# Residual add of the first output product moved to VectorE, with other orders in the first units and the tail

**Trace summary.** One profiled execution on the slowest core, in us unless ns is written; L12 is line 12 of the kernel. 1 busy time (PEld: TensorE's weight loads), 2 busy tenths in 40 slices (PEclk: granted clock), 3 DMA queues, 4 the chain that ended last, 5 costly groups with the idle time before them and its releaser, 6 DMA issues.

```text
span 2580.3 us, 39983 instructions
## 1 busy us (share of the span) xinstructions
PE 2468.9 (96%) x14168; PEld 2259.7 (88%) x14168; DVE 1532.0 (59%) x2946; ACT 1170.2 (45%) x2671; POOL 894.1 (35%) x824
## 2 busy tenths in 40 slices
PE   6999999999999879999999999999999999899997
PEld 5999999999987667777999999998888899788885
DVE  7999778867734333211454554434665665788884
ACT  5777776766655432100101001003665566666662
POOL 4667566644322201111222222323222222243333
PEclk9999999999999989999999999999999999899999
DMA  5354544444555453872445455456686565544541
GB/s 196 132 177 141 202 166 148 152 164 166 188 176 169 156 169 125 255 215 105 113 101 125 115 112 128 102 142 206 227 285 231 181 206 189 182 144 161 174 144 66
DMA packets 274344, 421.60 MB, mean 163 GB/s; under 512 B 78072, under 2 KB 192528, under 8 KB 267008
## 3 DMA queue, kind: packets, MB, share of 16 engines
q1 hardware_dynamic: 270048, 375.48, 47.1%
q10 hardware_dynamic: 4128, 44.00, 5.2%
HBM read 299.76 MB, written 163.68 MB: 180 GB/s over the span
## 4 chain that ended last, share of the span: by engine, by line
PE 57%; DMA 2%; DVE 2%; ACT 1%; SPq 1%; issue 1%; POOL 0%; ACTq 0%; DVEq 0%; POOLq 0%
PE p_pair L2381 13%; PE p_pair L1662 7%; PE p_pair L1663 7%; PE p_pair L1664 7%; PE p_pair L1626 4%; PE p_pair L1628 4%; PE p_pair L1627 4%; PE p_pair L2371 3%; PE p_tps L2351 2%; PE g_score L2343 1%; PE g_score L2344 1%; PE g_score L2342 1%; PE p_pair L2373 1%; DMA g_kv_raw<-scratch_kv_rows 1%; PE p_tps L2463 1%
## 5 line engine op out<-in xcount | busy, mean ns | idle before, releaser
L531 PE MATMUL a_pair<-a_t_hi,a_w_hi 128*128 128x342 f32 (+1 forms) x1288 | 415.7, 323 | 18.0 <-issue 11.6
L533 PE MATMUL a_pair<-a_t_hi,a_w_lo 128*128 128x342 f32 (+1 forms) x1288 | 415.2, 322 | 0.0
L532 PE MATMUL a_pair<-a_t_lo,a_w_hi 128*128 128x342 f32 (+1 forms) x1288 | 414.4, 322 | 0.0
L1662 PE MATMUL p_pair<-p_ht_hi,p_q_hi 128*128 128x416 f32 (+1 forms) x960 | 335.9, 350 | 0.4 <-DVE p_turned L1796 0.4
L1663 PE MATMUL p_pair<-p_ht_lo,p_q_hi 128*128 128x416 f32 (+1 forms) x960 | 335.7, 350 | 0.0
L1664 PE MATMUL p_pair<-p_ht_hi,p_q_lo 128*128 128x416 f32 (+1 forms) x960 | 334.4, 348 | 0.0
L1855 POOL TENSOR_TENSOR p_q_out<-p_q_out,p_turned 128x416 f32<-128x416 f32 (+1 forms) x120 | 142.1, 1199 | 397.3 <-DVE p_turned L1796 327.4
L531 PEld LDWEIGHTS a_pair<-a_t_hi,a_w_hi 128*128 128x128 f32 x1288 | 245.9, 191 | 21.5 <-issue 21.0
L1794 DVE TENSOR_TENSOR p_q_out<-p_pair,p_table 128x416 f32<-128x416 f32 (+1 forms) x120 | 93.0, 775 | 284.9 <-PE p_pair L1664 147.6
L532 PEld LDWEIGHTS a_pair<-a_t_lo,a_w_hi 128*128 128x128 f32 x1288 | 245.4, 190 | 0.0
L533 PEld LDWEIGHTS a_pair<-a_t_hi,a_w_lo 128*128 128x128 f32 x1288 | 245.0, 190 | 0.0
(11 more groups left out here) (256 smaller groups left out, 6134.7 us busy)
## 6 DMA issues: line engine op xcount, KB each, us to landing
a_w_raw<-a_w_in SPq DMA_DIRECT2D x48, 1024.0 KB, 4.9
out_cache_kv_g_sample<-cache_kv_g ACTq DMA_DIRECT2D x40, 684.0 KB, 4.5
p_table<-rope_columns SPq DMA_DIRECT2D x60, 416.0 KB, 3.2
scratch_q_tiles<-p_q_out SPq DMA_DIRECT2D x48, 512.0 KB, 5.7
g_q_raw<-scratch_q_tiles SPq DMA_DIRECT2D x48, 512.0 KB, 4.8
scratch_partial<-g_parts SPq DMA_DIRECT2D x32, 520.0 KB, 5.3
g_parts<-scratch_partial SPq DMA_DIRECT2D x32, 520.0 KB, 4.9
g_rows_hi<-scratch_ht_tiles SPq DMA_DIRECT2D x29, 512.0 KB, 5.8
```

The lines of the kernel that those rows point to most:

```text
L531: nc.tensor.matmul(out, hi[:, k, :], th, start=k == 0, stop=False)
L532: nc.tensor.matmul(out, hi[:, k, :], tl, start=False, stop=False)
L533: last = nc.tensor.matmul(out, lo[:, k, :], th, start=False, stop=k == KH - 1)
L1662: nc.tensor.matmul(out, hi, ht_hi[:, k, cols], start=(k == 0), stop=False)
```

**Old kernel.**

| what | value |
|---|---|
| time, median of 3 runs (lowest to highest) | 2580.22 us (2577.77 to 2580.47) |
| the profiled execution: own time / span | 2582.08 us / 2580.3 us |
| busy: PE / DVE / ACT / POOL | 2468.9 / 1532.0 / 1170.2 / 894.1 us |
| mean granted TensorE clock | 0.983 of full speed |
| first square of a token chunk on VectorE, GpSimd idle | 1.59 us |
| TensorE waiting in the first output product for y remainders (690 to 935 us) | 10.8 us, 7 times |
| job 15, first 24 products after the wait / three products later at full clock | 6.92 us / 0.23 us apart each |
| last store issued / end of the span | 2576.09 / 2580.3 us |

**Computes.**

```python
def conv_layer(x, past, g_pre, w_in, w_conv, w_out, g_post):
    b_gate, c_gate, u_in, z = jnp.split(rms_norm(x, g_pre) @ w_in, 4, axis=-1)
    u = c_gate * u_in
    up = jnp.concatenate([past.astype(u.dtype), u], axis=1)
    y = b_gate * causal_short_conv(up, w_conv, T)
    out = (y * jax.nn.silu(z)) @ w_out            # the first output product
    return x + rms_norm(out, g_post), up[:, -(CONV_W - 1):]
...
k_p, v_p = shared_kv(hp, kv_norm, w_kv, pos_p)
q, z = b_queries(rms_norm(hp, b_norm_pre[j]), b_w_in[j], pos_p)
res = [band_attn_prompt(q[:, :, g], k_p[:, :, g], v_p[:, :, g], WINDOWS[g], DILATIONS[g]) for g in range(N_GROUPS)]
hp = hp + rms_norm(merge_groups(res, z, b_w_out[j]), b_norm_post[j])
```

**Modification.**

- First units: the squares of the third and fourth token chunk go from VectorE to ScalarE, ahead of the split of weight 2; ScalarE scales each chunk right after its square.
- Convolution: the shorter weight lead (`dip`) stays at the first pass boundary alone (units 15 and 16), not at the second.
- First output product: the residual add goes from GpSimd to VectorE, right after the scaling and ahead of the next y remainder; ScalarE's list of 17 tiles is written out instead of a loop.
- Tail: the final of job 13 comes after the remainders for job 15; the Newton steps of the last job run on VectorE; the last final and its store are cut into two halves of columns.

```diff
         def dip(n, j):
             u = n % UNITS
-            return 2 * (n > 0 and (u == UNITS - 1 and n < TOTAL - 1 and j > 0 or u == 0))
+            return 2 * (n == UNITS - 1 and j > 0 or n == UNITS)
...
             def add_squares(p, c):
                 pool.wait_ge(s_sq, 4 * p + c + 1)
-                if p == 0 and c == 3:
-                    pool.wait_ge(s_t[2], 2)
...
             finish(TOTAL - 1)
-            after.adds(pool)
...
             def square_tokens(p, c):
                 kh, k2 = divmod(c, 2)
                 act.wait_ge(s_x[c], 16 * (p + 1))
+                if p == 0:
+                    if c == 3:
+                        act.wait_ge(s_total, 1)
+                    dst = t1[:].rearrange("p k n -> p (k n)").rearrange("p (a n) -> p a n", a=2) if c == 2 else squared
+                    nc.scalar.activation(dst[:] if c == 3 else dst, x[:, kh, 2 * k2:2 * k2 + 2, :],
+                                         ACT.Square).then_inc(s_sq, 1)
+                    return
...
             weight_hi(1)
+            square_tokens(0, 2)
+            scale(2)
+            square_tokens(0, 3)
+            scale(3)
+            for k in range(2):
+                token_hi(0, 2, k)
             weight_hi(2)
             for k in range(2):
-                scale(2 + k)
-                token_hi(0, 2, k)
+                token_hi(0, 6, k)
             weight_hi(3)
-            for k in range(2):
-                token_hi(0, 6, k)
...
             for k in range(2):
                 token_lo(0, "b12", k)
-            square_tokens(2)
             weight_lo(1)
-            square_tokens(3)
...
-        with act.Fori(0, LOOPS) as i:
-            for u in range(2):
-                norms(2 * i + u, u, i)
-        for t in TAIL:
+        for t in range(NT + 1):
             norms(t, t % 2, t // 2, ahead=t + 2 <= NT)
...
     def low_and_norms(dve):
+        def add(t, u, i):
+            n = NS if isinstance(t, int) and t == NT else P
+            dve.wait_ge(s_x[u], 16 * i + 16)
+            dve.wait_ge(s_hstore[u], 16 + 16 * i)
+            dve.wait_ge(s_hnstore[u], 16 + 16 * i)
+            dve.wait_ge(s_normed, t + 1)
+            nc.vector.tensor_tensor(h_buf[u][0:n, :], x_buf[u][0:n, :], normed[0:n, :], ALU.add).then_inc(s_h, 1)
+
...
                                            op0=ALU.mult, op1=ALU.mult).then_inc(s_normed, 1)
+            add(t, u, i)
             if ahead:
                 y_low(dve, t + 2, u)
...
         def store_y(j):
             t, n, b = OUT_TILES[j], out_height(j), j % 2
+            if j == OUT_JOBS - 1:
+                for half in range(2):
+                    cols = slice(half * BANK, (half + 1) * BANK)
+                    sp.wait_ge(s_y, j + 1 + half)
+                    sp.dma_start(y_prompt[t * P:(t + 1) * P, cols], h_buf[b][:, cols]).then_inc(s_ystore[b], 16)
+                return
...
+    def newton_steps(engine, unit, j):        # the old GpSimd rstd(j), for either engine
...
-        final(IN_LOOP - 1)
         for j in range(IN_LOOP, OUT_JOBS):
             times_gain(j, 0)
             if j + 1 < OUT_JOBS:
                 for x in range(2):
                     gated_lo(j + 1, x)
+            if j == IN_LOOP:
+                final(IN_LOOP - 1)
             times_gain(j, 1)
             rstd_guess(j)
-            final(j)
+            if j + 1 < OUT_JOBS:
+                final(j)
+        newton_steps(dve, nc.vector, OUT_JOBS - 1)
+        for half in range(2):
+            last_half(half)
...
-        for j in range(IN_LOOP - 1, OUT_JOBS):
-            rstd(j)
+        for j in range(IN_LOOP - 1, OUT_JOBS - 1):
+            newton_steps(pool, nc.gpsimd, j)
```

More of the change, by code:

```diff
@@ L751, in square_tokens @@
                 dve.wait_ge(s_x[c], 16)
-                if c == 3:
-                    dve.wait_ge(s_total, 1)
                 src = x[:, kh, 2 * k2:2 * k2 + 2, :]
-                third = t1[:].rearrange("p k n -> p (k n)").rearrange("p (a n) -> p a n", a=2)
-                dst = (scales[0][:], squared[:], third, squared[:])[c]
+                dst = (scales[0][:], squared[:])[c]
                 nc.vector.tensor_tensor(dst, src, src, ALU.mult).then_inc(s_sq, 1)
@@ L1061 @@
 ConvOutput = namedtuple("ConvOutput", "load_weights load_tile split_weight low_weight load_gain loads_and_stores "
-                        "products norms low_and_norms adds y_high y_low")
+                        "products norms low_and_norms y_high y_low")
 def conv_output_programs(nc, x_prompt, x_sample, y_t, w_out, norm_post, h_rows, hn_rows, place, at, out_ps, square, eps,
@@ L1257, in low_and_norms, with norms @@
     def low_and_norms(dve):
-        def norms(t, u, ahead=True):
+        def add(t, u, i):
[5 more added lines that the diff above has]
+            nc.vector.tensor_tensor(h_buf[u][0:n, :], x_buf[u][0:n, :], normed[0:n, :], ALU.add).then_inc(s_h, 1)
+        def norms(t, u, i, ahead=True):
             n = NS if isinstance(t, int) and t == NT else P
@@ L1278, in low_and_norms @@
             for u in range(2):
-                norms(2 * i + u, u)
+                norms(2 * i + u, u, i)
         for t in TAIL:
[L1281 to L1298, removed]
+            norms(t, t % 2, t // 2, ahead=t + 2 <= NT)
     return ConvOutput(load_weights, load_tile, split_weight, low_weight, load_gain, loads_and_stores, products,
-                      high, low_and_norms, adds, y_high, y_low)
+                      high, low_and_norms, y_high, y_low)
 HD = 128
@@ L2308, in loads_and_stores @@
         for b in range(2):
-            sp.wait_ge(s_ystore[b], 16 * len(range(b, OUT_JOBS, 2)))
+            sp.wait_ge(s_ystore[b], 16 * (len(range(b, OUT_JOBS, 2)) + (b == (OUT_JOBS - 1) % 2)))
     def products(pe):
@@ L2715, in weights_lo @@
             nc.vector.tensor_tensor(dst, w_raw[n % RAW][:], high, ALU.subtract).then_inc(s_wlo, 1)
+    def newton_steps(engine, unit, j):
+        n = out_height(j)
+        mean, r, e = scratch[0:n, 0:1], stat[0:n, 2:3], scratch[0:n, 1:2]
+        engine.wait_ge(s_guess, 3 * j + 3)
+        for x in range(3):
+            steps = 12 * j + 4 * x
+            if steps > 0:
+                engine.wait_ge(s_newton, steps)
+            unit.tensor_tensor(e, r, r, ALU.mult).then_inc(s_newton, 1)
+            engine.wait_ge(s_newton, steps + 1)
+            unit.tensor_tensor(e, e, mean, ALU.mult).then_inc(s_newton, 1)
+            engine.wait_ge(s_newton, steps + 2)
+            unit.tensor_scalar(e, e, -0.5, 1.5, ALU.mult, ALU.add).then_inc(s_newton, 1)
+            engine.wait_ge(s_newton, steps + 3)
+            unit.tensor_tensor(r, r, e, ALU.mult).then_inc(s_newton, 1)
     def sums_and_lows(dve):
@@ L2865, in final, with last_half @@
                                            in1=h_buf[b][0:n, :], op0=ALU.mult, op1=ALU.add).then_inc(s_y, 1)
+        def last_half(half):
+            j = OUT_JOBS - 1
+            b, cols = j % 2, slice(half * BANK, (half + 1) * BANK)
+            if half == 0:
+                dve.wait_ge(s_h[b], 16 * (j // 2 + 1))
+                dve.wait_ge(s_newton, 12 * j + 12)
+                dve.wait_ge(s_copy, 2 * j + 2)
+            nc.vector.scalar_tensor_tensor(out=h_buf[b][:, cols], in0=out_sb[b][:, cols], scalar=stat[:, 2:3],
+                                           in1=h_buf[b][:, cols], op0=ALU.mult, op1=ALU.add).then_inc(s_y, 1)
         def sample_queries_of(x):
@@ L3025, in weigh_first @@
               .then_inc(s_weigh, 1)
[L3027 to L3042, removed]
         pool.wait_ge(s_qrot, q_jobs)
@@ L3064, in low_parts @@
             if i == 1 and out_job(a - 1) is not None:
-                rstd(out_job(a - 1))
+                newton_steps(pool, nc.gpsimd, out_job(a - 1))
             if c in queries_in:
```

**After the run.** New time over old: 0.9917, so faster.

The changed kernel took 2560.32 us (median of 4 runs, 2558.85 to 2560.90) beside 2580.34 us for the kernel before in the same session: ratio 0.9917, 95% interval 0.9898 to 0.9937. That is 20 us faster, forecast were 11.5 us; the time lies 0.7 us under the forecast range.

What follows compares the result with a forecast made beforehand. TensorE, busy 2468.9 of 2580.3 us, was taken as the bound, so only its waits could pay. First units -2.5, output product -3.2 and tail -5.8 sum to -11.5 us: forecast 2569 us, 8 in 10 between 2561 and 2575.5.

Steps and rivals of the forecast that it cites:

- the output product's interior: Output product, tiles before the last: of TensorE's 10.8 us waiting for y remainders, 2 us come back; another round mostly paces them.
- The add at the last tile: Output product, last tile: residual add falls from GpSimd's 2.40 to about 1.28 us, shortening the chain onward by 1.2 us.
- First units: Start of the kernel: without both squares VectorE reaches the token remainders sooner, against TensorE's 4.15 us wait; net -2.5 us.
- The 1 us charged for ScalarE's longer list: First units: ScalarE's longer list ahead of the third weight delays the product before by about 1 us.
- Pass boundary: Convolution, pass boundary without the smaller lead: about 0.
- Tail: Kernel's end: remainders 3.4 us sooner, restart 1 us, Newton steps 2.3 instead of 3.37 us, halved store 0.4: -5.8 us.
- The rival: Output product: VectorE's serial list with the add paces the tiles, 15 times 1.28 us, ending near 2588; slower had 0.03.

**Why the prediction was wrong.**

The main cause of the measured gain of 20 us is the first output product, where the slow round of the tiles is gone: 173.6 instead of 185.3 us from the scaling of the first row tile to that of the last. That round was slow because two things came together in it. In every second tile ScalarE's loop reloaded two activation tables of 1.28 us each; and this put the residual add on GpSimd beside VectorE's pass for the y remainder (the low part of the input of a later product), where one of the two passes was stretched by 1.0 to 2.2 us. Taking away the reloads or the add on GpSimd is enough. The direction was right, the size was not.

- **The failed step: the output product's interior, sized at 2 us.** The prediction read that TensorE waited 10.8 us there for y remainders, and gave back 2 us, since another round than the add (row store, load of y, split) paces the tiles. It gave the written-out list of ScalarE no price at all. The kernel before loaded fourteen tables in that loop, the changed one loads one. ScalarE's last operation of a tile came 10.8 us (tile without reloads) and 13.75 us (tile with them) after the one before (815.55, 826.35, 840.10 us), 24.55 us a pair, where TensorE needs 21.84 (10.92 a tile). The six such pairs took 22.6 to 24.6 us, 142.8 together against 131.0 for TensorE. With the loop written out in the kernel before and nothing else, the stage took 173.4 us and the kernel 11.8 us less (ratio 0.9948, interval 0.9930 to 0.9966). In 145 us of the stage ScalarE's waits for the add fell by this from 14.7 to 1.2 us, while its waits for the load of y grew from 39.5 to 55.8 us: the round that the prediction took for the pace had room. With the loop put back into the changed kernel the stage stayed at 173.7 us, because VectorE's add of 1.22 us shortens a tile with reloads to 11.45 us; with the add put back on GpSimd it stayed at 173.6 us, and no add took more than 2.42 us. With both put back it was 182.0 us, and with table loads forced into the written-out list beside GpSimd's add 184.5 us.
- **How the loss split.** 8.2 of the 11.7 us are the waits that vanish from TensorE's list (10.8 to 2.6 us). The rest is not in that list; from 865 to 889 us, near the stage's end, the mean granted clock was 0.93 of 2.4 GHz before, and 1.00 in the changed kernel from 833 to 871 us; 24 times 0.07, 1.7 us, is an estimate of that part. The remainder was not taken apart.
- **The loads.** The Trainium skill's page "ScalarE: Activation LUTs", section "What ACT_TABLE_LOAD costs", gives about 1283 ns for the load and 1380 ns of drain, 2.66 us in all. The traces agree with the load (1283 ns each), but show no drain: the row before ended at 851.59 us, the load ran from 851.61 to 852.89, the square began at 852.90. From start to start the square came 2.46 us behind the row with a load and 1.06 us without (840.10 to 841.16), so a load cost 1.40 us. The Trainium skill's page "ScalarE activation tables: per-element evaluation and per-set limits", section "Table sets in the compiler and the runtime", says that the loads are placed per block; that fits a loop body that loads at each turn and a straight list that does not.
- **The add at the last tile: -1.2 us forecast, confirmed.** From the last scaling to the next phase it took 15.3 to 15.5 us in the four other kernels with GpSimd's add and 14.1 to 14.2 us in the kernels with VectorE's. (The profile of before has 14.7 us, so between the two profiles it shows as 0.6.)
- **First units: -2.5 us forecast, 5.4 measured; the gain came by another way.** The prediction had VectorE reach the token remainders sooner without the squares. It did not: counted from TensorE's first product (14.37 us before, 13.59 after) VectorE began them at 11.88 us before and at 12.58 after. What fell was their length, 5.44 to 1.65 us, because GpSimd's adds of the squares, which ran beside them from 25.55 to 30.95 us, are now over at 24.13 us. So the wait of 4.15 us was for the stretched remainders; the stretched square of 4.16 us, which the prediction named, was not what held them. The 1 us charged for ScalarE's longer list is there: the product before the wait began 1.0 us later, counted in the same way. Left out was the clock: between 32 and 40 us, behind the wait, the mean granted clock was 0.79 of 2.4 GHz before and 1.00 after, by estimate 1.7 us (8 times 0.21). 4.15 - 1.0 + 1.7 is 4.8 us. Counted from the first product, the first snap came at 52.7 us before, at 48.1 in the changed kernel and at 52.7 again in the changed kernel with the old first units: 4.6 us.
- **Pass boundary: about 0 forecast, 3.1 us between the two profiles, open.** TensorE's waits near the second boundary were 1.9 and 4.0 us before, 1.1, 1.3 and 2.0 us after. The kernels with the new lead took 614.3 to 615.5 us over the passes, the two with the old one 616.1 and 617.4; but counted on to the first scaling the two groups overlap, 644.8 to 646.6 and 646.2 to 647.6 us. No run isolates it.
- **Tail: -5.8 us forecast, 6.3 measured.** The wait for the remainders of job 15 fell from 4.05 to 0.43 us, its next 24 products, counted to ScalarE's square, took 5.75 instead of 6.96 us (the prediction's 24 times 0.23 is 5.5, not 5.6), and from ScalarE's last square to the end of the span it took 9.3 instead of 10.8 us. In that last stretch the twelve Newton steps took 2.4 us on VectorE and 3.3 on GpSimd. The two kernels with the old tail took 59.9 and 61.4 us there, all with the new one 53.6 or 53.7.
- **The rival** was the add in VectorE's serial list as a new pace of the tiles, 19 us. It did not come: the tiles followed each other in 10.92 us, with TensorE busy for the whole of each stretch from 708 to 858 us.

Whether the moved add earns anything beside the written-out list, apart from the 1.2 us at the end, no timing here resolves: the kernel with GpSimd's add and all other edits was timed once, at 2552.1 us, and its 8.2 us under the changed kernel are no more than the 8.3 us that it took less in a stretch that no edit touches.

**What to carry to other kernels.**

Before costing an edit that unrolls a loop, look in the trace for work that the loop itself makes, such as activation table loads on its first operations. Where several edits act on one round, the round has slack up to the pace of the slowest engine, and their gains do not add: compute the round's length with each alone. A wait of the bound engine is worth its whole length once the round that feeds it falls below that engine's pace, so ask which round it is and how far it lies above. Where a pass of VectorE or GpSimd is longer than the same pass elsewhere, look at what ran beside it on the other of the two, and whether the edit moves them apart.

**What the runs showed that was not expected.**

- An activation table load takes 1.28 us in line, with no idle time around it, and in a loop of two tiles two of them came back each turn (14 loads, 17.9 us of ScalarE).
- GpSimd and VectorE hold each other up in float32 passes; in the collisions read here the pass that started first kept its length. VectorE's remainder from 858.01 us kept its 1.22 us, and GpSimd's add from 858.05 took 3.45 instead of 2.40 us; the add from 810.51 us kept its 2.40 us, and the remainder from 810.52 took 3.47 us. So starts that differ by hundredths of a microsecond decide which engine loses. VectorE's square of a token chunk took 1.59 us alone and 4.16 us beside GpSimd's add, which kept 3.15 us (ScalarE does the square in 1.33 us). The Trainium skill, page "GPSIMD Engine Reference", section "Specifications", says that the two share SBUF interfaces and contend when VectorE has two SBUF inputs; the traces agree.
- In the tail before, four of GpSimd's Newton steps on a 128x1 tile took 1.17 to 1.25 us each beside VectorE's passes over 128x1024, where the next eight took 0.19 us each: part of what the final of job 13 waited for.
- Identical work in the stretch without edits took 1600.2 to 1613.4 us over eight profiled executions.
